# Two plain tiles in place of four ahead of the seven-product units of the second feed-forward

### What is the reference?

```python
def rms_norm(x, g):
    y = x * lax.rsqrt(jnp.mean(x * x, axis=-1, keepdims=True) + EPS)
    return y * g

def swiglu(h, w_gate, w_up, w_down):
    return (jax.nn.silu(h @ w_gate) * (h @ w_up)) @ w_down

x = x + 0.5 * swiglu(rms_norm(x, ffn1_norm), ffn1_gate, ffn1_up, ffn1_down)
x = x + hybrid_mixer(rms_norm(x, mix_norm), ...)
x = x + 0.5 * swiglu(rms_norm(x, ffn2_norm), ffn2_gate, ffn2_up, ffn2_down)   # D_FF = 2816
return rms_norm(x, final_norm)
```

### What does the change do?

The second feed-forward gets two plain tiles and 20 units; the first keeps four and 18. Constants, slab numbers and the semaphore counts follow from that. In the second feed-forward GpSimd makes only S1 and S3; VectorE makes S2 and S4, two additions before its split of up slab 1 and two behind it, ahead of the first gate product. ScalarE makes the scaled copies right behind the root and its copy of up slab 1 behind them; the high parts of S1 to S4 move from tile 2 to tile 1, ahead of its SiLU, and all four low parts move into tile 1, behind the split of unit 0's gate slab. M2 of units 0 and 1 no longer waits for a gate product there, and the first `raw_u` loads wait for the output projection alone.

```diff
-PLAIN = 4
+PLAINS = [4, 2]
-FAST = FT - PLAIN
+FASTS = [FT - p for p in PLAINS]
+UNITS_DONE = [0, FASTS[0], FASTS[0] + FASTS[1]]
...
-                    sp.wait_ge(slab_used, up0 + 2)
+                    sp.wait_ge(slab_used, up0 if f else up0 + 2)
...
                 pool.wait_ge(xg_ready, KT * (f + 1))
+                if f:
+                    pool.tensor_tensor(s1, a22, a21, ALU.subtract).then_inc(differences_made, 1)
+                    pool.tensor_tensor(s3, a11, a21, ALU.subtract).then_inc(differences_made, 1)
+                    return
...
                         root(2 * f)
-                        split_hi(s + (3 if f else 4))
+                        if f == 0:
+                            split_hi(s + 4)
                         for k in range(0 if f else HK, KT):
                             scaled_x(gi, k)
+                        if f:
+                            split_hi(s + 3)
                         copy_rms(2 * f)
-                    act.wait_ge(gate_scaled, PLAIN * f + m + 1)
+                    if m and f:
+                        sums_hi()
+                    act.wait_ge(gate_scaled, PLAINS[0] * f + m + 1)
                     act.activation(gate_s[:, m % 2, :], gate_s[:, m % 2, :], ACT.Silu).then_inc(silu_done, 1)
-                    if m and m < PLAIN - 1:
+                    if m and m < PLAINS[f] - 1:
                         split_hi(s + 3)
                     if m == 2:
-                        act.wait_ge(s_made, 6 * (f + 1))
-                        for j in range(HK):
-                            act.activation(s_hi[:, j, :, :], s_raw[:, j, :, :], ACT.Copy).then_inc(s_hi_ready, 1)
-                    if m == PLAIN - 1:
+                        sums_hi()
+                    if m == PLAINS[f] - 1:
                         ga(0, 0)
                         gb(0, 0)
 
+                def sums_hi():
+                    act.wait_ge(s_made, 10 if f else 6)
+                    if f:
+                        act.wait_ge(differences_made, 2)
+                    for j in range(HK):
+                        act.activation(s_hi[:, j, :, :], s_raw[:, j, :, :], ACT.Copy).then_inc(s_hi_ready, 1)
...
                         invert(2 * f)
+                        if f:
+                            first_sums()
                         split_lo(s + (3 if f else 4))
+                        if f:
+                            second_sums()
                         dve.wait_ge(rinv_ready, 2 * f + 1)
                     dve.wait_ge(slab_used, s + 1)
                     dve.tensor_tensor(gate_s[:, b, :], ps[:, GATE_BANK[m], :], rinv[:], ALU.mult)\
                         .then_inc(gate_scaled, 1)
                     if m > (f == 0):
                         split_lo(s + 2)
-                    if m == PLAIN - 1:
-                        sums_lo(HK - 1)
-                    if m == PLAIN - 1:
+                    if m == PLAINS[f] - 1:
+                        for j in range(0 if f else HK - 1, HK):
+                            sums_lo(j)
                         ga(0, 0)
                         gb(0, 0)
...
+                def first_sums():
+
+                    dve.wait_ge(xg_ready, KT * (f + 1))
+                    dve.tensor_tensor(s2, a11, a22, ALU.add).then_inc(s_made, 1)
+                    dve.tensor_tensor(s4, a11, a12, ALU.subtract).then_inc(s_made, 1)
+
+                def second_sums():
+
+                    dve.wait_ge(s_made, 7)
+                    dve.tensor_tensor(s2, a21, s2, ALU.subtract).then_inc(s_made, 1)
+                    dve.wait_ge(differences_made, 1)
+                    dve.wait_ge(s_made, 8)
+                    dve.tensor_tensor(s4, s1, s4, ALU.add).then_inc(s_made, 1)
```

More of the change, by code:

```diff
@@ L86 @@
 UP1 = 0
-DN1 = UP1 + 2 * PLAIN + FAST
+DN1 = UP1 + 2 * PLAINS[0] + FASTS[0]
 MX = DN1 + DOWN_SLABS
@@ L90 @@
 UP2 = WO + KT
-DN2 = UP2 + 2 * PLAIN + FAST
+DN2 = UP2 + 2 * PLAINS[1] + FASTS[1]
 END = DN2 + DOWN_SLABS
@@ L390, in load_unit @@
                 v = 2 * i + b
-                s = up0 + 2 * PLAIN + b
+                s = up0 + 2 * PLAINS[f] + b
                 if isinstance(i, int) and i == 0:
-                    load(s, up_w[f, v + PLAIN, 0], 0)
+                    load(s, up_w[f, v + PLAINS[f], 0], 0)
                 else:
-                    sp.wait_ge(t4_ready, v + (FAST * f - 1))
-                    sp.dma_start(raw[:, slot(s), 0:UPW], up_w[f, v + PLAIN, 0]).then_inc(raw_loaded[slot(s)], 16)
+                    sp.wait_ge(t4_ready, v + (UNITS_DONE[f] - 1))
+                    sp.dma_start(raw[:, slot(s), 0:UPW], up_w[f, v + PLAINS[f], 0]).then_inc(raw_loaded[slot(s)], 16)
                 if isinstance(i, int) and i == 0:
-                    sp.wait_ge(slab_used, up0 + 2)
+                    sp.wait_ge(slab_used, up0 if f else up0 + 2)
                 else:
-                    sp.wait_ge(gc_lo, v + (FAST * f - 1))
-                sp.dma_start(raw_u[:, b, :], up_w[f, v + PLAIN, 1]).then_inc(u_loaded[b], 16)
+                    sp.wait_ge(gc_lo, v + (UNITS_DONE[f] - 1))
+                sp.dma_start(raw_u[:, b, :], up_w[f, v + PLAINS[f], 1]).then_inc(u_loaded[b], 16)
             def load_ffn(f, up0, dn0):
-                for m in range(2 if up0 == 0 else 0, PLAIN):
+                for m in range(2 if up0 == 0 else 0, PLAINS[f]):
                     for half in range(2):
@@ L408, in load_ffn @@
                     load_unit(f, up0, b, 0)
-                with sp.Fori(1, FAST // 2) as i:
+                with sp.Fori(1, FASTS[f] // 2) as i:
                     for b in range(2):
@@ L485, in sums @@
                 v = 2 * i + b
-                s = up0 + 2 * PLAIN + b
+                s = up0 + 2 * PLAINS[f] + b
                 pool.wait_ge(raw_loaded[slot(s)], 16 * i + loads(s))
-                pool.wait_ge(u_loaded[b], 16 * i + 16 * (FAST // 2 * f + 1))
+                pool.wait_ge(u_loaded[b], 16 * i + 16 * (UNITS_DONE[f] // 2 + 1))
                 if not (isinstance(i, int) and v + f == 0):
-                    pool.wait_ge(ga_lo, v + FAST * f)
+                    pool.wait_ge(ga_lo, v + UNITS_DONE[f])
                 pool.tensor_tensor(t_raw[:, T1, :], raw[:, slot(s), 0:HW], raw_u[:, b, 0:HW], ALU.add)\
@@ L521, in unit_sums @@
                     sums(f, up0, b, 0)
-                with pool.Fori(1, FAST // 2) as i:
+                with pool.Fori(1, FASTS[f] // 2) as i:
                     for b in range(2):
@@ L648, in pair @@
                         mean_squares(phase)
-                    if m == PLAIN - 1:
+                    if m == 3:
                         pe.wait_ge(h_ready, FT * f + 2)
@@ L672, in m1_m2 @@
                     v = 2 * i + b
-                    s = up0 + 2 * PLAIN + b
+                    s = up0 + 2 * PLAINS[f] + b
                     g_hi, g_lo = w_hi[:, slot(s), :], w_lo[:, slot(s), :]
                     if isinstance(i, int) and i == 0:
-                        pe.wait_ge(gate_scaled, PLAIN * f + 1 + b)
+                        pe.wait_ge(gate_scaled, PLAINS[0] * f + 1 + b)
                     else:
-                        pe.wait_ge(c21_scaled, v + (FAST * f - 1))
+                        pe.wait_ge(c21_scaled, v + (UNITS_DONE[f] - 1))
                     wait_slab(s, 2 * i)
@@ L703, in m6_m5_m7 @@
                         pe.wait_ge(s_lo_ready, HK * (f + 1))
-                    pe.wait_ge(ga_lo, v + (FAST * f + 1))
-                    pe.wait_ge(snap_ready[0], v + (FAST * f + 1))
+                    pe.wait_ge(ga_lo, v + (UNITS_DONE[f] + 1))
+                    pe.wait_ge(snap_ready[0], v + (UNITS_DONE[f] + 1))
                     blocks(A_BANK[b], s_block(S2), sum_hi[:, T2, :], sum_lo[:, T2, :], False)\
@@ L708, in m6_m5_m7 @@
                     if isinstance(i, int) and i == 0:
-                        pe.wait_ge(h_ready, FT * f + (PLAIN if b else 1))
+                        pe.wait_ge(h_ready, FT * f + (PLAINS[f] if b else 1))
                     else:
-                        pe.wait_ge(c12_done, v + (FAST * f - 1))
+                        pe.wait_ge(c12_done, v + (UNITS_DONE[f] - 1))
                     def fifth(js):
                         return blocks(B_BANK[b], s_block(S1), sum_hi[:, T1, :], sum_lo[:, T1, :], True, js)
-                    last = isinstance(i, int) and v == FAST - 1
+                    last = isinstance(i, int) and v == FASTS[f] - 1
                     if last:
@@ L730, in ffn_up @@
                     pair(0)
-                for m in range(1, PLAIN):
+                for m in range(1, PLAINS[f]):
                     pair(m)
@@ L748, in two_units @@
                     m6_m5_m7(i, 1)
-                with pe.Fori(1, FAST // 2 - 1) as i:
+                with pe.Fori(1, FASTS[f] // 2 - 1) as i:
                     two_units(i)
-                two_units(FAST // 2 - 1)
-                m4_m3(FAST // 2 - 1, 1)
+                two_units(FASTS[f] // 2 - 1)
+                m4_m3(FASTS[f] // 2 - 1, 1)
             def ffn_down(f, dn0):
```

(57 more changed lines are left out.)

55 lines of the change are left out of this document (28 added, 27 removed).

### Where does the old version spend its time?

How to read it: one execution, slowest core, us unless ns; L and a number is a source line. 1 busy time by engine, 2 the same in 40 slices (tenths; PEclk the granted TensorE clock), 3 DMA queues, 4 the chain that set the end, 5 groups by cost and what they waited for, 6 DMA issues and landing times.

```text
span 951.4 us, 16549 instructions
## 1 busy us (share of the span) xinstructions
PE 941.7 (99%) x6290; PEld 843.0 (89%) x6290; DVE 685.9 (72%) x956; ACT 435.9 (46%) x686; POOL 358.2 (38%) x241
## 2 busy tenths in 40 slices
PE   9999999999999999999999999999999999999997
PEld 7899999999888889777899788889999999988887
DVE  6699999998543375677578964379999999833444
ACT  7565454556522233654534323544555555632331
POOL 0777777762010135110100015387767676000001
PEclk9999999999999999999999999999999999999999
DMA  6323333232222325222212123233242322232322
GB/s 211 117 105 109 112 95 125 88 131 71 90 100 100 104 79 170 75 74 78 72 57 68 46 88 106 71 133 112 89 132 88 125 96 98 80 100 77 102 99 89
DMA packets 31104, 94.27 MB, mean 99 GB/s; under 512 B 4464, under 2 KB 7712, under 8 KB 31056
## 3 DMA queue, kind: packets, MB, share of 16 engines
q1 hardware_dynamic: 29120, 90.28, 28.8%
q0 software_dynamic: 1648, 3.07, 1.3%
q10 hardware_dynamic: 288, 0.26, 0.1%
HBM read 90.38 MB, written 2.42 MB: 98 GB/s over the span
## 4 chain that ended last, share of the span: by engine, by line
PE 86%; DVE 6%; POOL 2%; ACT 2%; issue 1%; DMA 1%; SPq 0%; DVEq 0%; ACTq 0%; POOLq 0%
PE ps L572 27%; PE ps L574 26%; PE ps L573 26%; POOL h L516 2%; DVE w_lo L1496 1%; DVE s_lo L1553 1%; PE ps L851 1%; PE ps L931 1%; PE ps L872 1%; PE ps L904 1%; ACT h L1126 1%; DVE states L1883 1%; ACT w_hi L1118 1%; DMA x<-xT 0%; PE ps L861 0%
## 5 line engine op out<-in xcount | busy, mean ns | idle before, releaser
L1496 DVE TENSOR_TENSOR w_lo<-raw,w_hi 128x1024 fp32r<-128x1024 f32 (+2 forms) x128 | 195.9, 1530 | 146.0 <-ACT w_hi L1118 146.0
L1118 ACT ACTIVATE w_hi<-raw 128x1024 fp32r<-128x1024 f32 (+2 forms) x128 | 131.3, 1026 | 193.1 <-PE ps L574 193.1
L572 PE MATMUL ps<-xg_hi,w_hi 128*128 128x256 f32 (+1 forms) x528 | 178.2, 338 | 0.8 <-DVE w_lo L1496 0.6
L574 PE MATMUL ps<-xg_hi,w_lo 128*128 128x256 f32 (+1 forms) x528 | 175.0, 331 | 0.0
L573 PE MATMUL ps<-xg_lo,w_hi 128*128 128x256 f32 (+1 forms) x528 | 174.8, 331 | 0.0
L572 PE MATMUL ps<-s_hi,sum_hi 128*128 128x256 f32 x576 | 160.1, 278 | 1.2 <-ACT snap L1213 0.9
L573 PE MATMUL ps<-s_lo,sum_hi 128*128 128x256 f32 x576 | 159.4, 277 | 0.0
L574 PE MATMUL ps<-s_hi,sum_lo 128*128 128x256 f32 x576 | 159.2, 276 | 0.0
L573 PE MATMUL ps<-h_lo,w_hi 128*128 128x512 f32 x330 | 128.4, 389 | 0.0
L572 PEld LDWEIGHTS ps<-xg_hi,w_hi 128*128 128x128 f32 x528 | 99.9, 189 | 19.1 <-issue 8.2
L572 PEld LDWEIGHTS ps<-s_hi,sum_hi 128*128 128x128 f32 x576 | 108.3, 188 | 2.0 <-issue 1.7
(11 more groups left out here) (255 smaller groups left out, 1891.5 us busy)
## 6 DMA issues: line engine op xcount, KB each, us to landing
raw<-up_w SPq DMA_DIRECT2D x50, 512.0 KB, 4.1
raw<-down_w SPq DMA_DIRECT2D x38, 512.0 KB, 3.2
raw_u<-up_w SPq DMA_DIRECT2D x36, 512.0 KB, 3.2
raw<-t_w SPq DMA_DIRECT2D x15, 512.0 KB, 3.2
raw<-out_w SPq DMA_DIRECT2D x8, 512.0 KB, 3.2
raw<-nat_w SPq DMA_DIRECT2D x4, 576.0 KB, 3.8
x<-xT SPq DMA_DIRECT2D x8, 256.0 KB, 4.8
out<-x SPq DMA_DIRECT2D x8, 256.0 KB, 2.2
```

Source lines behind the costliest of these rows:

```text
L572: pe.matmul(out_ap, a[0], b[0], start=first, stop=False, skip_group_check=resumed)
L574: return pe.matmul(out_ap, a[1], b[0], start=False, stop=last, skip_group_check=resumed)
L1118: act.activation(dst, raw[:, slot(s), 0:w], ACT.Copy).then_inc(hi_ready, 1)
L1496: dve.tensor_tensor(lo, raw[:, slot(s), 0:w], hi, ALU.subtract).then_inc(lo_ready, 1)
```

### What were the times without the change?

| what | before |
|---|---|
| median of 3 runs | 952.77 us (952.31 to 952.8) |
| profiled execution: its own time, its span | 953.2 us, 951.4 us |
| busy in the span: PE, PEld, DVE, ACT, POOL | 941.7, 843.0, 685.9, 435.9, 358.2 us |
| 595.13 to 608.60 us, plain tile 0: PE, DVE, ACT, POOL busy | 13.20, 5.07, 3.75, 3.32 us |
| 608.60 to 619.90 us, tile 1: PE, DVE, ACT, POOL busy | 11.12, 5.37, 9.45, 5.90 us |
| 619.90 to 641.70 us, tiles 2 and 3: PE, DVE, ACT, POOL busy | 21.79, 15.82, 10.39, 17.73 us |
| 660 to 811 us, units: PE, DVE, ACT, POOL busy | 150.13, 144.72, 79.50, 108.47 us |
| granted TensorE clock in all these stretches | 1.00 |

### What was expected?

TensorE was taken to set the second feed-forward's time except where operands come late, at M6: 629.4 + 19.5 - 644.8 is +4.1 us on the old time. Forecast 956.6 us, between 953.6 and 959.6 us.

### What happened to the run time?

The kernel now needs 0.62% more time.

The kernel takes 958.74 us (957.9 to 959.85) against 952.78 us before: a ratio of 1.0062, 95% interval 1.005 to 1.0074, or 5.96 us more.

The account below looks back on a forecast made before the run.

Parts of the forecast that it names:

- The mechanism: Second feed-forward: M6 waits for activation sums that lost two covering tiles, VectorE working beside GpSimd; M6 at 629.4 us.
- the shift of M6 plus two steps of a unit: Second feed-forward: old time plus M6's move from 644.8 to 629.4 us plus 19.5 us, giving +4.1 us.
- The term that was too small: VectorE behind the scaled copies: four sums and one weight split at 2.1 us each beside GpSimd, ending near 618.4 us.
- the terms held: VectorE's chain to M6: gate products, SiLU, tile product to 621.2 us, gate slab split to 622.5, low parts to 628.1.
- the waits: TensorE in the second feed-forward: about 2.7 us of waiting before M1 and 4 us before M6.
- The rival of the prediction: VectorE and GpSimd sums without mutual slowing, 1.22 us apiece: M6 near 623.1 us, 950.5 us; faster by over 0.2% had 0.08.

### Why was the prediction right?

The kernel got slower by 5.96 us, from 952.78 to 958.74 us, where 956.6 us was forecast with a range of 953.6 to 959.6 us. The mechanism was the forecast one, and one term of its sum was too small.

**The main cause.** VectorE and GpSimd held each other up in the stretch that the change shortened. Behind the scaled copies VectorE has four additions and a weight split of 1.22 us each; beside GpSimd's part of the additions and its weight sums they took from 607.8 to 620.1 us. With the same VectorE instructions, but with GpSimd's two additions replaced by copies on ScalarE and its weight sums held back, they were done at 613.3 us and the kernel took 952.97 us: 5.8 of the 5.96 us gone. With GpSimd's weight sums alone held back it took 957.65 us, and with its two additions moved to VectorE besides, so that VectorE had more to do, 956.1 us: again faster. The second addition and the split need nothing that GpSimd makes, so this is not a wait for its results.

**They take turns.** Undisturbed, VectorE starts such an instruction every 1.14 us. GpSimd's six additions before took 17.16 us with three VectorE splits among them: (17.16 - 3 x 1.14) / 6 is 2.29 us each. With two tiles and all six additions on GpSimd they took 16.11 us with two splits among them, 2.30 us each. One of each is 3.43 us, and VectorE's second addition and its split take 3.42 and 3.41 us in the change, their starts 3.34 us apart. GpSimd's 512-element sums start 1.25 us apart where they run alone; one of them and one of VectorE's is 2.39 us, and in the change VectorE's last two additions take 2.30 us, 2.22 us apart. From start to start the pairs stay 0.1 to 0.2 us below the sums. The time in a row therefore holds the wait for the other engine. The Trainium skill's page "SBUF — State Buffer", section "SBUF: two separate sides", says that VectorE and GpSimd share a pair of ports under "an **exclusive lock**, not a bandwidth split", held for a whole instruction, where VectorE's instruction has two SBUF inputs and GpSimd's reads SBUF. The traces agree: a VectorE instruction and a GpSimd instruction side by side take 3.34 us from start to start, within 0.1 us of the sum of both engines' times, and the gate product, which has one input in PSUM, stayed at 0.68 us beside GpSimd.

**Why it reaches the end.** The prediction put the end on one instruction, unit 0's product M6, the first that needs the activation sums, and took the new time as the old one plus the shift of M6 plus two steps of a unit, 19.5 us. That held: M6 moved from 644.8 to 630.8 us, 14.0 us forward, and the sum gives +5.5 us. Before, M6 had two more plain tiles, some 22 us, ahead of it, and the additions on GpSimd were hidden behind them. With two tiles the chain from the scaled copies to the low part of T1 and T2 on VectorE is longer than TensorE's work: TensorE waited 1.23 us ahead of tile 1's up product, 2.56 us ahead of M1 and 2.12 us ahead of M6, and ran M1 and M2 1.6 us longer at the lower clock. These 7.5 us, less the 2.25 us that two units win over two tiles by their steps (a plain tile is 48 matmuls 0.2266 us apart, 10.88 us, and a unit 9.75 us), are 5.2 us. The trace after also stood 0.2 us later at the root of the mean squares; the other runs had the root between 601.9 and 602.6 us, so that much lies within their scatter. Behind M6 the lower clock cost unit 0 another 1.6 us. The prediction did not foresee that, and its sum held because before the change units 1 and 2 took 0.3 and 1.1 us longer than the usual step, which after it they did not: in this it was lucky.

**The term that was too small.** The prediction took 2.1 us for each of the four additions and the split, as a split beside GpSimd had shown before, and so an end near 618.4 us. They ended at 620.1 us: one at 1.23, two at 3.4 and two at 2.3 us. The row of 2.1 us was a single split that came while a GpSimd instruction was already under way, 0.9 us above the 1.22 us of the split alone; two other splits beside the same additions took 2.20 and 2.36 us. In the change VectorE's instructions stand back to back, so that each waits for one whole GpSimd instruction, and that is longer for 1024 elements than for 512. From there the terms held: gate products, SiLU and tile product to 622.7 us, the split of unit 0's gate slab, low parts in 5.7 us against 5.6 forecast. M6 was forecast at 629.4 us and started at 630.8 us. Of the waits, 2.7 us ahead of M1 and 4 us ahead of M6 were forecast; they came as 2.56 and 2.12 us, the second shortened by M1 and M2 at the lower clock, and 1.23 us ahead of tile 1's up product, which was not forecast. Two sums of the prediction are also a little off: five times 2.1 us behind 607.7 us ends at 618.2 and not 618.4 us, and 4.1 us on top of 952.8 us is 956.9 and not 956.6 us.

**The rival of the prediction.** It said that without the mutual hold-up M6 would start near 623.1 us and the time be 950.5 us. With GpSimd kept away from VectorE's additions M6 started at 625.1 us and the kernel took 952.97 us: the hold-up that was taken out of the additions came back in part in the low parts, which then met the held weight sums (6.8 us for the four in place of 5.7). Free of GpSimd the four would be some 4.6 us, an estimate from 1.14 us each; in the runs with two tiles they took 5.7 to 7.9 us, so the 950.5 us itself was not tested. By the prediction's own terms, five instructions at 1.22 in place of 2.1 us bring M6 from 629.4 to 625.0 us and not to 623.1 us. Even with all additions left out and four plain copies by ScalarE in their place the kernel took 952.47 us, no faster than before by more than its interval, and M6 still waited 2.05 us. In none of the runs with two tiles did the 2.25 us come through; what two tiles would win with sums that cost nobody anything stays open.

**The two parts of the change.** The sharing helps where there are two tiles: with GpSimd making all six additions the kernel took 962.56 us. With four tiles and the sharing it took 955.53 us, 2.65 us above the kernel before, because VectorE's additions stood ahead of the weight splits that tiles 1 and 2 needed (waits of 1.23 and 0.29 us) and because all low parts then stood in the last plain tile (0.93 us ahead of M6).

### What carries over to other kernels?

Work that is split between VectorE and GpSimd on SBUF operands need not run in parallel: price the pair as the sum of both engines' times, and look for rows of one operation and size with two durations, where the longer is the shorter plus one GpSimd instruction. Before stages that hide a preparation are removed, add up the serial chain of the preparation to the first instruction that needs it and compare it with what is left to cover it; a gain of 2.25 us, as here, is gone with the first wait of that length. Where one of the two engines is twice as fast at the operation, as VectorE here with 1.14 against 2.29 us, giving it the whole can be faster than sharing: 956.1 against 957.65 us here, GpSimd's weight sums held back in both.

### What did the runs show of the hardware that was not expected?

TensorE's granted clock fell after short waits. In the change, by stretches (columns: busy us and instructions of PE, PEld, DVE, ACT, POOL, then the granted clock, the DMA share and GB/s):

```profile
621.50:624.00 2.50, 0.03 (x1) 0.00 (x0) 2.48 (x4) 2.50 (x3) 0.00 (x0) 1.00 0.00 0
624.00:626.40 2.40, 2.31 (x11) 2.34 (x12) 2.40 (x2) 2.40 (x4) 2.11 (x1) 0.56 0.00 0
626.40:628.70 2.30, 2.29 (x15) 2.09 (x13) 2.30 (x3) 2.30 (x4) 0.00 (x0) 0.72 0.49 164
628.70:630.80 2.10, 0.00 (x0) 0.02 (x1) 2.10 (x3) 1.60 (x3) 0.00 (x0) 1.00 0.17 70
630.80:634.80 4.00, 3.99 (x21) 4.00 (x22) 3.96 (x5) 0.39 (x1) 3.92 (x3) 0.57 0.01 4
```

After 2.56 us without a matmul the matmuls started 0.21 us apart in place of 0.12, at 1.2 in place of 2.4 GHz, and after 2.12 us once more; in a run with all the activation additions left out a wait of 2.05 us left the clock at 1.00. These rows give no length of wait at which it falls: the 2.12 us came shortly behind the first fall. The first fall lay in time that TensorE would have waited for M6 anyway. The second made unit 0 1.6 us longer, from M6 to unit 1's M1 (5.79 against 4.17 us before), yet unit 3 started 25.3 us behind M6 against 25.1 us before: before the change, units 1 and 2 took 10.08 and 10.88 us from M1 to the next M1, where the usual step is 9.75 us (0.86 us of it a wait of TensorE for a ScalarE copy), and after it 9.76 us each, which took the loss up.
